# Four loads for a bias and moved work on VectorE in an encoder step on eight cores

**Profiler page.** How to read it: one execution, slowest core, us unless ns; L and a number is a source line. 1 busy time by engine, 2 the same in 40 slices (tenths; PEclk the granted TensorE clock), 3 DMA queues, 4 the chain that set the end, 5 groups by cost and what they waited for, 6 DMA issues and landing times.

```text
span 318.9 us, 8740 instructions; the slowest of 8 cores (317.7 to 319.1 us)
## 1 busy us (share of the span) xinstructions
PE 306.5 (96%) x3733; PEld 273.7 (86%) x3733; DVE 261.6 (82%) x373; ACT 213.4 (67%) x349; POOL 7.4 (2%) x17
## 2 busy tenths in 40 slices
PE   8899999999999999999999989999999999999991
PEld 3798987889886776888899879998999999999991
DVE  1699899859765756799996998978799999989954
ACT  2899655287653564978757959333888888789911
POOL 0000000001110110000000000000000000000000
PEclk9999999999999999999999999999999999999997
DMA  6996568876510224794999599599999999999101
GB/s 140 286 331 226 156 190 63 129 249 216 186 66 6 66 100 144 248 291 141 291 328 330 227 266 329 201 272 313 325 298 334 315 356 329 343 301 325 65 2 68
DMA packets 22013, 70.59 MB, mean 221 GB/s; under 512 B 2776, under 2 KB 5400, under 8 KB 21976
## 3 DMA queue, kind: packets, MB, share of 16 engines
q1 hardware_dynamic: 21976, 70.05, 71.4%
HBM read 68.26 MB, written 1.79 MB: 220 GB/s over the span
## 4 chain that ended last, share of the span: by engine, by line
PE 65%; DVE 22%; ACT 5%; issue 4%; DMA 2%; SPq 0%; ACTq 0%
DVE w L1343 11%; PE bank L1010 10%; PE bank L989 7%; PE bank L1074 7%; PE bank L1065 7%; PE bank L1013 5%; PE bank L1285 5%; PE bank L897 4%; PE bank L904 2%; DMA x_raw<-in_x_list 2%; DVE fail L1526 2%; PE bank L968 2%; PE bank L1182 2%; ACT w L570 2%; PE bank L1227 2%
## 5 line engine op out<-in xcount | busy, mean ns | idle before, releaser
L1343 DVE SCALAR_TENSOR_TENSOR w<-w_raw,w 128x1024 f16<-128x1024 f32 x100 | 118.7, 1218 | 10.7 <-ACT w L570 10.7
L570 ACT ACTIVATE w<-w_raw 128x1024 f16<-128x1024 f32 x100 | 100.8, 1051 | 1.9 <-DMA w_raw<-in_w_stream 1.5
L1010 PE MATMUL bank<-xn,w 128*128 128x132 f16 x960 | 65.0, 220 | 0.0
L1010 PEld LDWEIGHTS bank<-xn,w 128*128 128x128 f16 x960 | 57.5, 97 | 1.8 <-issue 0.7
L1013 PE MATMUL bank<-xn,w 128*128 128x132 f16 x480 | 37.7, 220 | 0.0
L1013 PEld LDWEIGHTS bank<-xn,w 128*128 128x128 f16 x480 | 30.2, 97 | 0.0
L1010 PE MATMUL bank<-act,w 128*128 128x132 f16 x352 | 23.8, 220 | 0.0
L1526 DVE TENSOR_TENSOR_SCAN fail<-fail 128x512 f32<-128x512 f32 x16 | 19.2, 1240 | 4.8 <-ACT fail L751 4.8
L989 PE MATMUL bank<-w,x 128*128 128x256 f16 x192 | 22.6, 273 | 0.0
L1074 PE MATMUL bank<-x,w 128*128 128x384 f16 (+1 forms) x144 | 22.5, 313 | 0.0
L1065 PE MATMUL bank<-w,x 128*128 128x256 f16 x192 | 21.8, 273 | 0.0
(11 more groups left out here) (229 smaller groups left out, 499.4 us busy)
## 6 DMA issues: line engine op xcount, KB each, us to landing
w_raw<-in_w_stream SPq DMA_DIRECT2D x114, 512.0 KB, 8.8
x_raw<-in_x_list SPq DMA_DIRECT2D x8, 528.0 KB, 10.2
bias<-rel_scratch SPq DMA_DIRECT2D x1, 1024.0 KB, 19.1
out_kb<-k_near SPq DMA_DIRECT2D x1, 576.0 KB, 3.8
own<-in_x_own SPq DMA_DIRECT2D x1, 528.0 KB, 4.6
w_raw<-in_w_stream SPq DMA_DIRECT2D x4, 128.0 KB, 8.1
w_raw<-in_w_stream SPq DMA_DIRECT2D x2, 256.0 KB, 10.0
ckb<-in_cache_kb SPq DMA_DIRECT2D x1, 512.0 KB, 5.4
```

Source lines behind the costliest of these rows:

```text
L570: act.activation(w16[:, w_place(i), 0, :, :], w_raw[raw_place(i)][:, :, :], ACT.Copy, scale=W_LIFT).then_inc(w_hi_done, 1)
L1010: pe.matmul(acc_of(s), w16[:, place, 0, s, :], x[:, m, k_of(s), :], start=first_of(s) and m == 0, stop=False)
L1343: dve.scalar_tensor_tensor(w16[:, w_place(i), 1, :, :], w_raw[raw_place(i)][:, :, :], W_LIFT, w16[:, w_place(i), 0, :, :], ALU.mult, ALU.s ...
```

**Starting point.**

| | before |
|---|---|
| time, median of 3 (lowest, highest) | 321.65 us (321.59, 322.03) |
| profiled execution: its own time / longest span of a core | 321.71 us / 319.1 us |
| spans of the 8 cores | 317.7 to 319.1 us |
| granted TensorE clock of the cores | 0.992 to 0.996 |
| TensorE busy (page, core 0) | 306.5 us, 96% |
| VectorE busy | 261.6 us, 82% |
| ScalarE busy | 213.4 us, 67% |
| DMA | 70.59 MB, mean 221 GB/s |

**Reference program.**

```python
qa, ka, va, qb, kb, vb, ga, gb = split(rms_norm(x, g0) @ w_in)
logits = qa @ ka.T * SCALE + rel_bias_block(table, ...)         # branch A, 8 heads
oa = sink_softmax(logits, sink) @ va
log_fail = where(vis, log_sigmoid(-z), 0)                       # branch B, z = qb @ kb.T * SCALE
ob = exp(z + cumsum(log_fail, reverse=True)) @ vb
mix = (sigmoid(ga) * (oa @ w_a) + sigmoid(gb) * (ob @ w_b)) @ w_out
x = x + rms_norm(mix, g1)
x = x + rms_norm((silu(gate) * up) @ w_down, g3)                # gate, up = rms_norm(x, g2) @ w_gate_up
```

**Patch.** The bias is loaded in four loads of two heads each. A load waits until the load before it has landed; the second to fourth stand between the loads of tiles 6 and 7. ScalarE waits for all four. On VectorE the scaled tokens `xog` 0 to 3 go from slot 12 to slot 11, the group around the reciprocal `own_back` from slot 5 to slot 3, one tile's split goes from slot 14 to slot 13, and one low half is done in the last gate/up pair between the scaled gate and the wait for its SiLU.

```diff
-SPLITS = [1, 1, 1, 2, 3, 1, 1, 1, 2, 2, 2, 1, 2, 1, 2]
+SPLITS = [1, 1, 1, 2, 3, 1, 1, 1, 2, 2, 2, 1, 2, 2, 1]
@@ sync
-            skewed = bass.AP(tensor=row.tensor, offset=row.offset, ap=[[1, P], [RELW, H_A], [1, 2 * P]])
-            sp.dma_start(bias[:, :, :], skewed).then_inc(bias_loaded, 16)
+            def load_bias(g):
+                need(sp, bias_loaded, 16 * g)
+                skewed = bass.AP(tensor=row.tensor, offset=row.offset + 2 * g * RELW, ap=[[1, P], [RELW, 2], [1, 2 * P]])
+                sp.dma_start(bias[:, 2 * g:2 * g + 2, :], skewed).then_inc(bias_loaded, 16)
+
+            load_bias(0)
             by_row = bass.AP(tensor=row.tensor, offset=row.offset + REL, ap=[[RELW, H_A], [SKEYS, DQ], [1, SKEYS]])
             sp.dma_start(s_bias[:, :], by_row).then_inc(s_bias_loaded, 16)
             sp.dma_start(cka[:, :], cache_ka).then_inc(cache_a_loaded, 16)
-            for i in (8, 6, 7):
-                load_w(i)
+            load_w(8)
+            load_w(6)
+            for g in range(1, 4):
+                load_bias(g)
+            load_w(7)
@@ scalar
-            act.wait_ge(bias_loaded, 16)
+            act.wait_ge(bias_loaded, 64)
@@ vector, slots
-                if n in (12, 13):
+                if n in (11, 13):
                     dve.wait_ge(pv_done, ITEMS.index(("Bs", 0)) + 1)
-                    for j in range(4 * (n - 12), 4 * (n - 12) + 4):
+                    for j in range(2 * (n - 11), 2 * (n - 11) + 4):
                         dve.scalar_tensor_tensor(xog[:, j, :], ...)
-                if n == 5:
+                if n == 3:
                     dve.tensor_scalar(own_scale[:, :], ...)
                     dve.wait_ge(own_scaled, 1)
                     dve.reciprocal(own_back[:, :], own_scale[:, :]).then_inc(own_scaled, 1)
@@ vector, pairs
-                for _ in range(0 if last else LOOP[pair] - (2 if pair else 3)):
+                for _ in range(1 if last else LOOP[pair] - (2 if pair else 3)):
                     split_lo(w_next)
                     w_next = next_split(w_next)
                 dve.wait_ge(gate_silu, pair + 1)
```

**Effect.** The kernel now needs 2.3% more time.

| | before | after |
|---|---|---|
| time, median of 6 runs each | 321.84 us | 329.76 us |
| lowest | 321.43 us | 328.99 us |
| ratio, 95% interval | | 1.0233 [1.0196, 1.0269] |
| profiled execution: its own time / longest span of a core | 321.71 / 319.1 us | 329.59 / 327.5 us |
| spans of the 8 cores | 317.7 to 319.1 us | 320.0 to 327.5 us |

The change makes the kernel slower by 7.9 us. The cores, which ended within 1.4 us of each other, are now spread over 7.5 us.

The account below looks back on a forecast made before the run. TensorE, fed without a gap where the change acts, was taken to nearly set the time. From 321.65 us, minus 1.4 for the moves, plus 8.8 for the stall and 1.2 for the clock, gave 330.2 us, range 325.5 to 334.5.

Parts of the forecast that it names:

- The chain of the stall: Load stream: second quarter leaves about 61.2 us, third lands 73.5, tile 7 leaves then, lands 81; second query group starts late.
- a fixed cost of 1.5 us: Bias loads: assumed part of each quarter's landing time, giving the upper end of 5 to 6.3 us each.
- The stall: TensorE, second query group: starts 8 to 9 us later than 74.42 us; entered in the sum as 8.8 us.
- each quarter's wait for the one before: Bias loads: each quarter waits for the previous to land, 5 to 6.3 us each, so tile 7 leaves at about 73.5.
- The gain of the moves: VectorE moves: removing TensorE waits of 1.0, 0.7 and 0.5 us gives back 1.4 us, at most 2.2.
- the last pair of the gate/up products: Last pair: a low half is done while it waits for ScalarE, removing a TensorE wait of 0.5 us.
- the upper bound given: TensorE's waits of 1.0, 0.7 and 0.5 us together can give back at most 2.2 us.
- The clock: TensorE after the pause: its clock may be lower for some groups, estimated to cost 1.2 us.
- The sum: Whole kernel: 321.65 - 1.4 + 8.8 + 1.2 = 330.2 us.
- Nothing behind it has slack of that size: Behind the second query group: TensorE is the limit, so a delay of 8 to 9 us is not absorbed.

**Why the prediction was right, and which terms were mis-sized.**

The cause of the 7.9 us is that three of the four quarters of the bias stand in the load stream behind the load of tile 6, which leaves only at 60.2 to 61.9 us, by core, and ahead of tiles 7 and 9. Tile 7 is then split at 74.7 to 81.0 us instead of 70.9 to 72.7, and TensorE waits 3.0 to 8.5 us, by core, ahead of the second query group. With the bias back in one load and the moves on VectorE kept the kernel took 319.89 us, with the four loads alone 330.70 us, and with the four quarters moved ahead of tiles 8, 6 and 7 it took 320.88 us (against 322.12, 322.12 and 322.98 us for the kernel before beside them).

- The chain of the stall (the second quarter leaves at 61.2 us, tile 7 behind the fourth, ScalarE's split, the eviction of the V group, the second query group) is what the trace shows: 61.36 us, then 71.74 where 73.5 was said, and the split of tile 7 at 81.00 us where 81 was said. That the last of these fits is luck in part: the second and third quarters took 5.0 us each on that core (4.0 to 5.0 us on the others) where the forecast took about 6.1 us, with a fixed cost of 1.5 us that no run shows (a quarter of 20.1 us is 5.0 us), and tile 7 took 9.2 us to land where 7.5 us were left for it. The stall was put at 8 to 9 us, and is 8.5 us on the slowest core. The other cores wait 3.0 to 7.2 us; the forecast had one number for all, and that happened to be the slowest core's, which sets the time.
- One reason in that chain was wrong: tile 7's lateness was laid to each quarter's wait for the one before. With these waits taken out tile 7 left at 63.73 us on the slowest core and was still split only at 80.38 us. What holds it is the transfer of 768 KB in 1 KB rows that was issued ahead of it, and the kernel before shows how slow that is: 20.1 us for 1 MB, where a tile of 512 KB takes 5.8 us. Why it is slow was not tested. The Trainium skill says under "DMA: Bandwidth & Descriptors", Queues, rings and completion order, that each DMA engine takes the descriptors of a ring in their order. By that rule an early issue behind a slow load gains nothing, and the 16.6 us that tile 7 then took from issue to landing agree.
- The gain of the moves was put at 1.4 us of at most 2.2 and is 2.2 us (with the bias in one load, ratio to the kernel before 0.9927 [0.9903, 0.9951]). The waits of 1.0 us (a scan held up by the scaled tokens) and 0.7 us (an output held up by the reciprocal) went in full, and so did 0.3 us ahead of the branch products, which had not been counted. The step that failed is the last pair of the gate/up products, where a low half was to be done while ScalarE works: its wait of 0.5 us became one of 0.4 us for the rest of `act`, which the third tile of the down projection needs; by the trace a low half of 1.13 us now stands ahead of it. The gain is 0.1 us. That the total of 2.2 us equals the upper bound given is chance, as 0.3 us of it were not in the bound and 0.4 us of the bound did not come.
- The clock was mis-sized: 1.2 us were estimated for the groups behind the pause. On the slowest core the groups between the stall and the first scores took 9.85 instead of 7.02 us at a granted clock that stood at 0.50 (1.2 of 2.4 GHz) up to 88 us, 2.8 us more, and on the other cores 1.4 to 2.5 us more; with the stall filled with products the clock stayed at 1.00 and the kernel took 327.34 us, by the ratios 2.4 us less than the changed one (of which up to 0.5 us are a somewhat shorter stall). The Trainium skill, "TensorE: Matmul & The Clock Gate", Part 1: The HAM clock gate, has it that the array's clock has a half and a full level and that activity decides between them. Both traces agree.
- The sum: -2.2 + 8.5 + 2.8 is 9.1 us on core 7, whose span grew by 9.0 (318.5 to 327.5 us). The forecast of 330.2 us came 0.4 us above the measured 329.76 partly because a gain and a cost were both put too low (by 0.8 and 1.6 us), and the stall was put at 8.8 us although the split times in the same working (81 and 72.66 us) give 8.3. Besides, the slowest core of before (319.1 us) was another one, so that the longest span grew by 8.4 us only.
- "Nothing behind it has slack of that size" held: with the four loads alone every later wait of TensorE (1.0, 0.7, 0.5, 0.3 us) was still there in full.

Left open: why the same 256 KB quarter lands in 3.1 to 7.6 us, on which core the quarters land late, and why a core with a longer wait can lose less to the clock.

**What to carry to other kernels.**

A load stream in program order is a queue with gates: before a load is put in, look which gate (a wait for a freed buffer) stands ahead of it, and who is behind it. A slow load of small rows belongs where the stream waits anyway (here 43 to 61 us; the one tile that it delays, tile 8, is split at 72 us at the earliest), not behind the gate and ahead of tiles that the next stage needs. Where a stall of TensorE can't be avoided, price it with the products behind it at half clock, by core, and take the slowest core.

**What the hardware showed that was not expected.**

A short wait can cost more than a long one. With tile 7 ahead of the quarters, the cores differ mainly in how long the sixth query group waits. Core 0 waits 1.17 us and keeps its clock; core 1 waits 2.25 us and runs at 0.50, then 0.66, although it is busy for 3.11 and then 4.00 of 4 us. Why this core and not the other is not shown. Timeline of TensorE and two stretches, core 0:

```profile
79.76 1.08 PE L1019 MATMUL bank<-xn,w 128*128 128x132 f16 x16 [1.17 <-ACT w L579]
```

```profile
84.00:88.00 4.00, 4.00 (x36) 3.45 (x37) 2.80 (x9) 2.99 (x8) 0.69 (x1) 1.00 0.92 251
88.00:92.00 4.00, 4.00 (x37) 3.17 (x35) 2.38 (x4) 1.66 (x3) 0.42 (x1) 1.00 0.23 82
```

and core 1:

```profile
82.39 1.08 PE L1019 MATMUL bank<-xn,w 128*128 128x132 f16 x16 [2.25 <-ACT w L579]
```

```profile
84.00:88.00 4.00, 3.11 (x37) 1.91 (x35) 3.38 (x6) 3.57 (x7) 0.23 (x2) 0.50 0.96 283
88.00:92.00 4.00, 4.00 (x26) 3.04 (x25) 2.84 (x8) 1.52 (x7) 1.11 (x1) 0.66 0.64 221
```

Their spans are 317.7 and 323.0 us. The first scores are 2.6 us apart (82.59 and 85.23 us), of which 1.55 us were there before the wait (the first query group starts at 71.48 and 73.03 us) and 1.1 us are the longer wait. The second scores are 5.2 us apart (89.58 and 94.77 us): 2.5 us more were lost behind the wait, at the low clock, over twice what the wait itself was longer by. Core 6 waits longer than core 1, 3.07 us, but is at 0.80 from 84 to 88 us and at 1.00 from there on, and its span is 321.2 us.

An issue of SyncE can itself be held. Where no quarter waits for the one before, three quarters and a tile are queued at once, and the next three issues (two stores of 144 KB, one tile) took 2.25, 2.47 and 2.55 us on the slowest core, 0.43 to 2.62, 2.44 to 2.91 and 2.27 to 2.66 us over all cores; in the kernel before the same three took 0.34 to 1.69, 0.43 to 1.81 and 0.34 us.
